# Turning the probabilities of twelve heads on VectorE with block transfers, in place of TensorE transposes

**Trace summary.** One profiled execution on the slowest core, in us unless ns is written; L12 is line 12 of the kernel. 1 busy time (PEld: TensorE's weight loads), 2 busy tenths in 40 slices (PEclk: granted clock), 3 DMA queues, 4 the chain that ended last, 5 costly groups with the idle time before them and its releaser, 6 DMA issues.

```text
span 1223.4 us, 16067 instructions
## 1 busy us (share of the span) xinstructions
PE 1212.2 (99%) x6186; PEld 1027.6 (84%) x6186; DVE 741.0 (61%) x907; ACT 559.7 (46%) x726; POOL 46.4 (4%) x55
## 2 busy tenths in 40 slices
PE   9999999999999999999999999999999999999997
PEld 8888888888888888888888888888888887888886
DVE  6654564564564564564564566664556678687886
ACT  6743343343343343343343356334345566374554
POOL 0100000000000000000000010000000000000000
PEclk9999999999999999999999999999999999999999
DMA  9965565555555555555565585645543444444532
GB/s 305 384 216 176 173 201 173 174 201 174 173 201 175 172 201 175 172 200 176 172 199 178 173 264 193 228 157 197 182 157 118 138 160 150 152 159 143 167 104 103
DMA packets 130159, 223.82 MB, mean 183 GB/s; under 512 B 7249, under 2 KB 40545, under 8 KB 129729
## 3 DMA queue, kind: packets, MB, share of 16 engines
q1 hardware_dynamic: 128096, 215.90, 53.1%
q0 software_dynamic: 1728, 7.10, 1.6%
q10 hardware_dynamic: 288, 0.18, 0.0%
HBM read 221.06 MB, written 2.10 MB: 182 GB/s over the span
## 4 chain that ended last, share of the span: by engine, by line
PE 96%; DVE 2%; issue 1%; ACT 0%; POOLq 0%; POOL 0%; DVEq 0%
PE acc L1188 22%; PE acc L1162 15%; PE acc L1164 15%; PE acc L1163 15%; PE acc L1189 11%; PE side L1162 2%; PE side L1164 2%; PE side L1163 2%; PE side L1353 2%; PE acc L1219 1%; PE side L1424 1%; DVE w_lo L1060 1%; PE side L1378 1%; PE side L1263 1%; PE acc L1223 1%
## 5 line engine op out<-in xcount | busy, mean ns | idle before, releaser
L788 DVE TENSOR_TENSOR w_lo<-w_raw,w_hi 128x2048 fp32r<-128x2048 f32 x153 | 350.4, 2290 | 315.9 <-ACT w_hi L526 314.7
L526 ACT CAST w_hi<-w_raw 128x2048 fp32r<-128x2048 f32 x153 | 291.6, 1910 | 313.2 <-PE acc L1164 202.5
L1188 PE MATMUL acc<-hT,w_hi 128*128 128x512 f32 x1216 | 431.8, 399 | 1.1 <-DVE arena L841 1.1
L1189 PE MATMUL acc<-hT,w_lo 128*128 128x256 f32 x1216 | 340.0, 280 | 0.0
L1188 PEld LDWEIGHTS acc<-hT,w_hi 128*128 128x128 f32 x1216 | 228.2, 188 | 55.6 <-DVE w_lo L1060 1.7
L1189 PEld LDWEIGHTS acc<-hT,w_lo 128*128 128x128 f32 x1216 | 229.4, 189 | 0.7
L1162 PE MATMUL acc<-w_hi,hT 128*128 128x512 f32 x480 | 187.6, 391 | 0.0
L1164 PE MATMUL acc<-w_hi,hT 128*128 128x512 f32 x480 | 187.0, 389 | 0.0
L1163 PE MATMUL acc<-w_lo,hT 128*128 128x512 f32 x480 | 186.8, 389 | 0.0
L1162 PE MATMUL acc<-w_hi,yT_hi 128*128 128x512 f32 x320 | 125.8, 393 | 1.1 <-DVE arena L841 1.1
L1164 PE MATMUL acc<-w_hi,yT_lo 128*128 128x512 f32 x320 | 124.6, 389 | 0.0
(11 more groups left out here) (218 smaller groups left out, 1087.7 us busy)
## 6 DMA issues: line engine op xcount, KB each, us to landing
w_raw<-in_ret_w_in SPq DMA_DIRECT2D x180, 512.0 KB, 4.3
w_raw<-in_nsa_w_in SPq DMA_DIRECT2D x112, 512.0 KB, 4.2
w_raw<-in_ret_w_out SPq DMA_DIRECT2D x64, 512.0 KB, 4.5
w_raw<-in_nsa_w_out SPq DMA_DIRECT2D x32, 512.0 KB, 4.5
w_raw<-in_ret_w_in SPq DMA_DIRECT2D x23, 256.0 KB, 4.9
res<-in_x SPq DMA_DIRECT2D x2, 1024.0 KB, 11.2
arena<-in_nsa_cmp_w_k POOLq DMA_DIRECT2D x1, 2048.0 KB, 12.0
arena<-in_nsa_cmp_w_v POOLq DMA_DIRECT2D x1, 2048.0 KB, 10.6
```

The costliest lines, as they stand in the source:

```text
L526: act.copy(w_hi[:, s, :, :], w_raw[:, s, :, :]).then_inc(hi_done, 1)
L788: dve.tensor_tensor(w_lo[:, s, :, :], w_raw[:, s, :, :], w_hi[:, s, :, :].bitcast(F32), ALU.subtract).then_inc(lo_done, 1)
L1188: pe.matmul(parts[m][:, :], w_hi[:, slot, i, w], hT[:, k, :, :], start=(k == 0), stop=False)
L1189: ins = pe.matmul(parts[m][:, 0:S], w_lo[:, slot, i, w], hT[:, k, 0, :], start=False, stop=(k == KT - 1))
```

**Starting point.**

| | before |
|---|---|
| time, median of 3 runs | 1225.18 us (1224.97 to 1225.66) |
| the profiled execution: its own time | 1225.26 us |
| its span | 1223.4 us |
| TensorE busy with matmuls | 1212.2 us (99%) |
| VectorE busy | 741.0 us (61%) |
| ScalarE busy | 559.7 us (46%) |
| GpSimd busy | 46.4 us (4%) |
| granted TensorE clock | 0.999 |
| share of TensorE in the chain of work that ended last | 96% |
| the 512 KB loads of the sparse layer's input weights, issue to landing | 4.2 us median |

**Reference program.**

```python
def masked_softmax(s, mask):
    p = jax.nn.softmax(jnp.where(mask, s, NEG_INF), axis=-1)
    return jnp.where(mask, p, 0.0)

# for each block of 128 queries, 4 groups of 4 heads, head width 128
pc = masked_softmax(sc, (dc >= 0)[None, :, None, None, :])     # 15 compressed keys
o_cmp = jnp.einsum('bqgrc,bcgd->bqgrd', pc, v_cmp)
ps = masked_softmax(...)                                       # selected blocks
o_slc = jnp.einsum('bqgrnk,bqgnkd->bqgrd', ps, vb)
pw = masked_softmax(sw, mw[None, :, None, None, :])            # window
o_win = jnp.einsum('bqgrk,bkgd->bqgrd', pw, vwb)
return gb[..., 0:1] * o_cmp + gb[..., 1:2] * o_slc + gb[..., 2:3] * o_win
...
y = jax.nn.silu(z.astype(jnp.float32)) * o.astype(jnp.float32)
return y.astype(h.dtype) @ w_out
```

**Modification.** For the first three heads of each group (MOVED, 12 of 16) TensorE no longer transposes the six tiles of the selected and window branches; the compressed tile stays with it. Instead VectorE writes the normalized probabilities in another order into a buffer of 768 columns (turn), and one vector transpose turns every 32x32 block within its 32 partitions (turned, in the place of prob). The blocks then have to change partitions: 12 of them (32 partitions by 192 elements) go by transfers, six issued by SyncE and six by ScalarE, and the 4 on the diagonal are copied by GpSimd. ScalarE and VectorE read the result from SBUF in place of PSUM, and the next head's scores wait for the transfers, because turned lies over prob. The last head of each group goes as before. ScalarE takes a moved head's probabilities one chunk later than before. VectorE's order also changes: three of the four pieces of a finished z or q projection are taken ahead of the low part of the next weights, the q scaling of two groups comes later, and in two groups the last head's low part comes one step earlier. GpSimd makes the group's values without the intermediate copy v_now.

```diff
...
+        turn = piece(6144, TURN)
+        prob = piece(6144 + TURN, 2, SCORES)
+        turned = piece(6144 + TURN, TURN)
+        by_keys = turn.rearrange("p (k t c) -> p k t c", k=QUADS, t=TILES)
...
+        MOVED = tuple(R * g + r for g in range(G) for r in range(R - 1))
+        MOVES = tuple([(a, k) for a in half for k in range(QUADS) if k != a] for half in ((0, 1), (2, 3)))
...
+        def block_from(a, k):
+            return turned[Q * a:Q * a + Q, k * TILES * Q:(k + 1) * TILES * Q]
+        def block_to(a, k):
+            return turn[Q * k:Q * k + Q, a * TILES * Q:(a + 1) * TILES * Q]
+        def turned_branch(b):
+            return by_keys[:, :, 3 * b:3 * b + 3, :].rearrange("p a t c -> p t a c")
...
+            def move_blocks(u):
+                sp.wait_ge(turned_done, moved_before(u) + 1)
+                for a, k in MOVES[0]:
+                    sp.dma_start(block_to(a, k), block_from(a, k)).then_inc(moved[0], 16)
...
+                    for u in turned_in(step_of(g, c) - 6):
+                        move_blocks(u)
...
+            def move_diagonal(u):
+                pool.wait_ge(turned_done, moved_before(u) + 1)
+                for a in range(QUADS):
+                    ins = pool.tensor_copy(block_to(a, a), block_from(a, a))
+                ins.then_inc(diagonal_moved, 1)
...
+            def move_blocks(u):
+                act.wait_ge(turned_done, moved_before(u) + 1)
+                for a, k in MOVES[1]:
+                    act.dma_start(block_to(a, k), block_from(a, k)).then_inc(moved[1], 16)
...
             def take_pT(g, r):
-                act.wait_ge(pT_psum, R * g + r + 1)
+                u = R * g + r
+                act.wait_ge(pT_psum, u + 1)
+                if u in MOVED:
+                    for by, blocks in zip(moved, MOVES):
+                        act.wait_ge(by, 16 * len(blocks) * (moved_before(u) + 1))
+                    act.wait_ge(diagonal_moved, moved_before(u) + 1)
                 for b in range(2):
-                    act.copy(pT[:, b, :, r * P:(r + 1) * P], side[b][:, 0:3 * P].rearrange("p (a b) -> p a b", a=3))
+                    to = pT[:, b, :, r * P:(r + 1) * P]
+                    if u in MOVED:
+                        act.copy(to.rearrange("p t (a c) -> p t a c", a=QUADS), turned_branch(b))
+                    else:
+                        act.copy(to, side[b][:, 0:3 * P].rearrange("p (a b) -> p a b", a=3))
                 act.copy(pTc[0:64 + 3 * NC, r * P:(r + 1) * P], side[1][0:64 + 3 * NC, 3 * P:4 * P]).then_inc(pT_ready, 1)
...
+                    probs = PROBS_AFTER[g]
+                    if c - 1 in probs and R * g + probs.index(c - 1) in MOVED:
+                        take_pT(g, probs.index(c - 1))
...
+                    if c in probs and R * g + probs.index(c) in MOVED:
+                        move_blocks(R * g + probs.index(c))
...
+                if moved_before(u):
+                    for by, blocks in zip(moved, MOVES):
+                        dve.wait_ge(by, 16 * len(blocks) * moved_before(u))
+                    dve.wait_ge(diagonal_moved, moved_before(u))
...
-                        dve.tensor_scalar(prob[:, b, a:z], prob[:, b, a:z], factor[:, t, b + 1:b + 2], None, ALU.mult)
+                        raised = prob[:, b, a:z]
+                        if u in MOVED:
+                            to = by_keys[:, :, 3 * b + t:3 * b + 2 * t + 1, :].rearrange("p k t c -> p t k c")
+                            ins = dve.tensor_scalar(to, raised.rearrange("p (t k c) -> p t k c", t=t + 1, k=QUADS), factor[:, t, b + 1:b + 2], None, ALU.mult)
+                        else:
+                            dve.tensor_scalar(raised, raised, factor[:, t, b + 1:b + 2], None, ALU.mult)
+                if u in MOVED:
+                    ins.then_inc(spread, 1)
...
+                if u in MOVED:
+                    dve.wait_ge(spread, moved_before(u) + 1)
+                    dve.wait_ge(prob_ready, u + 1)
+                    dve.transpose(turned, turn).then_inc(turned_done, 1)
...
             def low_pT(g, r):
-                dve.wait_ge(pT_ready, R * g + r + 1)
+                u = R * g + r
+                dve.wait_ge(pT_ready, u + 1)
                 for b in range(2):
-                    ins = dve.tensor_tensor(pT_lo[b][:, :, r * P:(r + 1) * P], side[b][:, 0:3 * P].rearrange("p (a b) -> p a b", a=3),
-                                            pT[:, b, :, r * P:(r + 1) * P].bitcast(F32), ALU.subtract)
+                    to, high = pT_lo[b][:, :, r * P:(r + 1) * P], pT[:, b, :, r * P:(r + 1) * P].bitcast(F32)
+                    if u in MOVED:
+                        to, high = (v.rearrange("p t (a c) -> p t a c", a=QUADS) for v in (to, high))
+                        whole = turned_branch(b)
+                    else:
+                        whole = side[b][:, 0:3 * P].rearrange("p (a b) -> p a b", a=3)
+                    ins = dve.tensor_tensor(to, whole, high, ALU.subtract)
                 ins.then_inc(pT_low, 1)
+            def low_before_residual(g):
+                c = VALUES_IN[g] - 1
+                return c if nsa_chunks(g)[c] == "out" and c in PROBS_AFTER[g] else None
...
-                    if c - 1 in PROBS_AFTER[g]:
-                        low_pT(g, PROBS_AFTER[g].index(c - 1))
+                    probs = PROBS_AFTER[g]
+                    if c - 1 in probs and c - 1 != low_before_residual(g):
+                        low_pT(g, probs.index(c - 1))
+                    if taken:
+                        to = silu_zT if c == 3 else qhT
+                        take_T(z_at(g) + c // 4, *(to[:, m, :] for m in range(4)), which=range(3))
                     if not known(g, 0) or c:
                         prepare(g, c)
                     if taken:
-                        to = silu_zT if c == 3 else qhT
-                        take_T(z_at(g) + c // 4, *(to[:, m, :] for m in range(4)))
+                        take_T(z_at(g) + c // 4, *(to[:, m, :] for m in range(4)), which=range(3, 4))
                     if c == VALUES_IN[g]:
                         combine(g)
                         if g == G - 1:
                             low_y(g)
+                    if c == low_before_residual(g):
+                        low_pT(g, probs.index(c))
                     if kind == "out":
                         add_residual(4 * q + c, c % 2, c % 4)
                     if scored:
                         head_probs(*scored)
                     if c == 4:
                         scale_T(silu_zT, (u0 + 1, u1 + 1))
-                    if c == 7 and kind == "q":
+                    if not known(g, G - 1) and c == SCALE_Q_AT[g]:
...
+                        if u not in MOVED:
+                            pe.transpose(side[b][:, i * P:(i + 1) * P], prob[:, b, at:at + P], ident[:, :])
...
```

More of the change, by code:

```diff
@@ L41 @@
 RET_HEADS = 8
+QUADS = 4
+Q = P // QUADS
 NSA_HEADS = 16
@@ L70, in trunk @@
     SCORES = 2 * NC + 3 * P
+    TILES = 6
+    TURN = TILES * P
     assert TT == 2 and DK == 256 and KV == COLS and R * DH == COLS and CG == RING == KPC == 4
@@ L119, in trunk @@
         head_rstd = sb("head_rstd", [P, TT])
-        negmax = sb("negmax", [P, TT, BRANCHES])
-        sums = sb("sums", [P, TT, BRANCHES])
+        negmax, sums = bn6[:, :, 0:BRANCHES], bn6[:, :, BRANCHES:2 * BRANCHES]
         factor = sb("factor", [P, TT, BRANCHES])
@@ L154, in trunk @@
             vc_parts = aside("vc_parts", [P, G, 112], F32R)
-        arena = sb("arena", [P, 7616])
+        arena = sb("arena", [P, 6144 + TURN + 2 * SCORES])
         def piece(at, *dims):
@@ L182, in trunk @@
         qhT = piece(5120, R, S)
-        prob = piece(6144, 2, SCORES)
-        v_now = piece(6144 + 2 * SCORES, 4, P)
+        turn = piece(6144, TURN)
+        prob = piece(6144 + TURN, 2, SCORES)
+        turned = piece(6144 + TURN, TURN)
+        by_keys = turn.rearrange("p (k t c) -> p k t c", k=QUADS, t=TILES)
         spare = [w[:, SPARE, :, :].rearrange("p k n -> p (k n)") for w in (w_hi, w_lo)]
@@ L241, in trunk @@
         pT_psum, pT_ready, pT_low, v_now_ready, pv_psum = sem("pT_psum"), sem("pT_ready"), sem("pT_low"), sem("v_now_ready"), sem("pv_psum")
-        v_now_taken, v_now_rounded = sem("v_now_taken"), sem("v_now_rounded")
+        v_now_rounded = sem("v_now_rounded")
+        spread, turned_done, diagonal_moved = sem("spread"), sem("turned_done"), sem("diagonal_moved")
+        moved = [sem("moved_by_sp"), sem("moved_by_act")]
         zT_ready = sem("zT_ready")
@@ L312, in trunk @@
         SILU_AT = (6, 6, 5, 6)
+        SCALE_Q_AT = (7, 10, 9)
         def scored_before(g, c):
@@ L318, in trunk, with moved_before, step_of, turned_in @@
         FIRST_SCORES = 4 * KV_GROUPS - 3
+        MOVED = tuple(R * g + r for g in range(G) for r in range(R - 1))
+        MOVES = tuple([(a, k) for a in half for k in range(QUADS) if k != a] for half in ((0, 1), (2, 3)))
+        def moved_before(u):
+            return sum(m < u for m in MOVED)
```

(53 more changed lines are left out.)

**Effect.** The kernel now needs 0.99% more time.

The changed kernel takes 1237.89 us (median of 4 runs, 1233.92 to 1239.49); the kernel before takes 1225.12 us (median of 4, 1224.97 to 1225.66). The ratio is 1.0099, with a 95% interval of 1.008 to 1.0117: slower by 1%, where the prediction had 1217.5 us and a range that ended at 1223.5.

What follows compares the result with a forecast made beforehand. The prediction took TensorE to bound the kernel where the change acts: 1225.2 - 7.8 (transposes) - 1 (new VectorE order) + 1 (new stalls) = 1217.4 us. It predicted 1217.5 us, range 1213.5 to 1223.5 us.

Steps and rivals of the forecast that it cites:

- TensorE's saving: On TensorE in the sparse layer: removing 72 transposes, 0.65 us for each of 12 heads, saves 7.8 us.
- The new order: VectorE frees the accumulators earlier, which may win back about 1 us of TensorE's idle time in the sparse layer.
- VectorE's new work: Transposes and scattered writes add up to 1.6 us a head, 19 us in all, mostly absorbed while VectorE has room.
- the scattered writes: VectorE's normalizing passes, now writing scattered, gain at most 0.6 us for a head's six tiles.
- The transfers: Moving blocks between partitions: most should be absorbed, since weights are prepared two chunks ahead; no separate size given.
- all new stalls: Allowance in the sum for new waits anywhere in the changed kernel: 1 us added.
- the two-chunk lead of the weights: Weights are prepared two chunks ahead, so most of VectorE's added work and the transfers should be absorbed.
- The forecast's slower way: VectorE waits for transfers, then is late with low weights; TensorE waits for 19 us: 1236 us; slower by over 0.2%: 0.11.

**Why the prediction was wrong.**

The change is slower because the transfers between partitions stand in a loop that paces the kernel, and because issuing half of them stops ScalarE: without the transfers the kernel took 1213.67 us, with them 1237.89, 24.2 us more. Measured step by step, each kernel with one thing more than the one above it:

| | us | step |
|---|---|---|
| before | 1225.1 | |
| the new VectorE order alone, with GpSimd's shorter way to the values | 1221.05 | -4.0 |
| and VectorE's scattered writes and block transposes, TensorE still transposing | 1220.74 | -0.3 |
| and without TensorE's 72 transposes; still no transfers | 1213.67 | -7.1 |
| and six issues a head on ScalarE, for whose landing nothing waits | 1226.32 | +12.7 |
| and the real transfers, SyncE's six and the diagonal copies among them, waited for: the change | 1237.89 | +11.6 |

In the other order the last two steps measure alike: SyncE's six transfers alone, waited for, add 10.8 us (1224.52), and ScalarE's six on top of them 13.4. The two shares are not independent, though: ScalarE's six alone, waited for, took 1254.91 us, because SyncE then loaded weights beside them (1232.54 us with SyncE made to wait until they had landed).

**TensorE's saving: right.** The prediction read 0.65 us a head from the starts of six transposes, 7.8 us in all. Put back on top of the kernel without transfers, they cost 7.1 us.

**The new order: right in sign, too small.** About 1 us was forecast; without moved heads it gives 4.0 us together with GpSimd's shorter way to the values, and the trace of that run has no wait of TensorE left in the sparse layer.

**VectorE's new work: right that it is absorbed, too large in size.** Up to 1.6 us a head was allowed. The transpose takes 0.98 us (1.0 forecast), the scattered writes cost nothing (348 and 281 ns, as before), and the whole, with the blocks read from SBUF in place of PSUM, adds no time (-0.3 us).

**The transfers: the step that failed.** The prediction said that they "should be absorbed", and put 1 us for all new stalls into the sum; they cost 24.2 us (1237.89 against 1213.67 without them). It gave the transfers no price of their own and asked only whether VectorE had room; it laid no head's steps end to end. Between a head's transpose and the next head's scores the trace shows five issues of 0.52 to 0.87 us in a row and 1.87 us from the sixth issue to its landing, 5.4 us in all at one head, in a loop with the scores, the exponentials, the low part of a weight chunk (2.20 us on VectorE), the probabilities and the transpose. In the second group of heads one head then takes 14.4 us on average (43.3 us for three) where TensorE sets 12.4 (37.1 us for three without transfers). The prediction held that the two-chunk lead of the weights would absorb that. The starts of the scores show that it did not: against the kernel without transfers they come 5.6 us late at the second group's first head and 24.9 us late at the last head, nearly the whole difference of the two traces (25.0 us). Moving fewer heads costs less for each: about 0.7 us a head for 4 heads, 1.0 for 8, 2.0 for 12. With the first head of each group alone, a head that went over TensorE behind a moved one caught up: in the third group its scores started 1.1 us later than with no head moved, those of the head behind it 1.1 us earlier. In the change the last heads of the first three groups, which also go over TensorE, made up 0.3 us at most.

The Trainium skill, "DMA: Bandwidth & Descriptors", in Anatomy of one DMA, gives a transfer issued by GpSimd a fixed cost of about 2.0 us, whatever its size, and a part that grows with the bytes. For 24 KB the runs agree: a median of 1.9 us from issue to landing where GpSimd issued, and in the change 2.0 us on ScalarE's queue and 1.8 on SyncE's. Its Rules for kernel authors say to join small transfers, since under 64 KB one pays mostly overhead, and to issue early and wait late; here twelve of 24 KB are issued as soon as their data exists, and VectorE has one low part of weights (2.25 us) to do before it waits for them.

**ScalarE as the issuer: not in the prediction at all.** It is an engine with work of its own, and its rounding of weights, copies and exponentials queue behind the issues, and behind its wait for the transpose that must come before them. Six issues a head for whose landing no step of the attention waits cost 12.7 us, this wait included. Given to GpSimd, the whole change took 1230.37 us, 7.5 less.

**The buffer that the next scores wait for is not the whole loop.** With half the tiles moved and a place of their own for the turned blocks, so that the scores need not wait, the kernel still took 1232.18 us: ScalarE takes the blocks ahead of the next head's exponentials, and VectorE their low part ahead of the next probabilities. A full-size place of its own was not tried, nor was taking the blocks a chunk later.

**The forecast's slower way named the right wait with the wrong consequence.** It had VectorE waiting for the transfers, then late with the low parts of the weights, and TensorE paying for all of VectorE's new work, 1236 us. VectorE did wait for the transfers, 35.0 us. But VectorE's new work is free, and no wait of TensorE was for a low part of weights: it waited for VectorE to take finished projections out of PSUM (6.9 + 3.5 us) and for its probabilities (5.4 + 2.3 us). It is luck that 1236 us lies near the measured 1237.89. The loss is issue and landing time, together with a lower clock. Between the profiled executions with and without transfers lie 25.0 us of span (1236.9 and 1211.9): 19.0 are added idle time of TensorE and 6.0 longer busy time for the same 6114 matmuls. Behind waits of 3.32 and 4.50 us the granted clock was 0.50, the 1.2 GHz level, for about 5.6 us each, then 1.00 again; behind the other waits of this layer it stayed at 1.00. The Trainium skill, "TensorE: Matmul & The Clock Gate", What's actually happening, says that TensorE's clock falls to half after idling and rises with activity; behind these two waits the trace agrees.

What stays open: how much of ScalarE's 12.7 us is the issues and how much its wait for the transpose before them. As to what they hold up, the trace of that run speaks for the copies: VectorE waited 18.7 us for them, where without issues it waited 1.9, while its wait for rounded weights did not grow (1.9 us, 2.3 without issues).

**What to carry to other kernels.**

Before work goes from a full engine to idle ones, lay the steps of one round end to end, issues and landings included, and compare that loop with the full engine's work in the same round; busy shares did not show it here. Count an issue as time of the engine that issues (0.61 us here, in program order), and with it the time that the engine stands waiting for the data; issue from an engine that has little behind it. A move that pays only where the round has slack can be made for some rounds: with the first head of each group alone, issued by SyncE and GpSimd, the kernel took 1218.58 us, ratio 0.9948 (0.9931 to 0.9964) to before, and the reordering that came along, with GpSimd's shorter way to the values, was worth 4.0 us of that without any head moved.

**What the runs showed of the hardware.**

- A 24 KB transfer of 32 partitions held ScalarE's queue for 0.61 us (median of 72 issues, 0.51 to 1.37), GpSimd's for 0.50 us.
- Small transfers landed late beside large ones: with ScalarE's six alone and SyncE loading 512 KB of weights at the same moment, one took 4.72 us from issue to landing, where 1.81 and 1.87 were seen without such loads beside it, and the kernel 1254.91 us; with SyncE made to wait until they had landed it took 1232.54 us. Half of the transfers cost more than all of them; in the change SyncE's own six issues kept its weight loads back.
- Writing the normalized probabilities in runs of 32 elements was as fast as writing them in one run (348 ns for 256 elements either way).
- GpSimd's four diagonal copies took 1.49 us at one head and 3.40 and 4.37 us at the next two, while VectorE was subtracting low parts of weights in SBUF; put behind six issues they took 1.51 and 1.49 us. No run isolates the cause.
